# Twenty instead of eighteen megabytes of expert matrices loaded ahead of the expert stage

## The edit

One more down matrix of the first quad (expert 1's) is loaded ahead, in two halves of 1 MB, into two places used this once: `blk(12, 2)` (the last two blocks of the arena) and the second half of `gm`, which held `merged` and holds the output at the end. The first half is issued behind the first up group's quarters, the second behind the first quad's down matrix 0, when the trunk's last projection is done. The tables that lay in `blk(12)` and `blk(13)` (`pos`, `wts`, `silu`, `hid`) go over tiles of the trunk that are no longer read. All later matrices move on by one ring place, so SyncE's loop is cut at another point: each turn begins behind the sixth matrix of a quad, and the first six of quad 1 are loaded ahead of the loop, the earliest of them against `first_done` 3 and `group_done` 1. The end of the last quad's loads is the same with other places.

```diff
@@ -217,9 +217,10 @@
         selw = sb("selw", [P, TT, QUAD, CAP], over="bkn", skip=256)
         selT = [sb(f"selT{b}", [P, T], over="bkn", skip=512 + 256 * b) for b in range(2)]
         scratch = sb("scratch", [P, 512], over="hT")
-        silu, hid = blk(13)[:, 0:512], blk(13)[:, 512:1024]
-        pos = blk(12)[:, 0:TT * NPOS].rearrange("p (t n) -> p t n", t=TT)
-        wts = blk(12)[:, 512:512 + TT * NPOS].rearrange("p (t n) -> p t n", t=TT)
+        silu = sb("silu", [P, HID], over="lora_up")
+        hid = sb("hid", [P, HID], over="gate_up")
+        pos = sb("pos", [P, TT, NPOS], over="poolw")
+        wts = sb("wts", [P, TT, NPOS], over="causal")
         lg = gate_up[:, 0:TT * 36].rearrange("p (t n) -> p t n", t=TT)
         rtmp = gate_up[:, TT * 36:]
         x2T = hT
@@ -231,12 +232,15 @@
         late_scan = sb("late_scan", [P, PIECE], over="bonus")
         chunk_place = [blk(0, 4), blk(4, 4), late_scan[:], blk(8, 4), slot(3), late_mixer[:], slot(0), slot(1)]
         early_place = slot(2)
+        early_half = [blk(12, 2), gm[:, 1].rearrange("p k t -> p (k t)")]
+        EARLY = 2
 
         full = ctx.enter_context(nc.semaphore("full"))
         drained = [ctx.enter_context(nc.semaphore(f"drained{b}")) for b in range(8)]
         loaded = [ctx.enter_context(nc.semaphore(f"loaded{n}")) for n in range(TRUNK_SLOTS)]
         chunk_in = [ctx.enter_context(nc.semaphore(f"chunk_in{n}")) for n in range(RING)]
         early_in = ctx.enter_context(nc.semaphore("early_in"))
+        half_in = [ctx.enter_context(nc.semaphore(f"half_in{n}")) for n in range(2)]
         SEMS = ("tri_ones_ok wts_ok x_in0 x_in1 par_in x_again quads_ok "
                 "table_ok out_done pool_chain ident_ok lora_in gateup_in "
                 "pool_in rw_in rb_in ones_ok masks_ok levels_ok dist_ok misc_ok rbcast_ok nf_in "
@@ -305,7 +309,7 @@
 
             if d == 0 and c == CHUNKS - 4:
                 return early_place, early_in, 16
-            r = c if d == 0 and c < RING else CHUNKS * d + c - 1
+            r = c if d == 0 and c < RING else CHUNKS * d + c - EARLY
             n = r % RING
             return chunk_place[n], chunk_in[n], j * 48 + 16 * (r // RING + 1) + (48 if n < 4 else 0)
 
@@ -353,6 +357,7 @@
             wait_drained(sp, "gg0", "gg1")
             first_quarter(2)
             first_quarter(3)
+            part_dma(sp, early_half[0], half_in[0], 2, 1, 0, 2, 0)
             sp.wait_ge(full, FULL["gB1b"])
             matrix(0, 0, 4, 0)
             sp.wait_ge(full, FULL["pB3"])
@@ -362,31 +367,42 @@
             matrix(0, 0, 7, 3)
             sp.wait_ge(full, FULL["wo3"])
             matrix(0, 0, 8, 0)
-            for e in range(1, QUAD):
-                sp.wait_ge(s["first_done"], e)
+            part_dma(sp, early_half[1], half_in[1], 2, 1, 2, 4, 0)
+            for e in (2, 3):
+                sp.wait_ge(s["first_done"], e - 1)
                 matrix(0, 0, 8 + e, e)
 
-            def quad_loads(j, d, first, last=False):
+            def load(j, d, c, first):
                 i = j * 2 + d
-                for c in range(CHUNKS - QUAD if last else CHUNKS):
-                    sp.wait_ge(s["group_done"], i * 3 + ((c + 4) // QUAD - 2 if c < RING else 1))
-                    matrix(j, d, c, sp.snap(first + c % QUAD, min_val=0, max_val=NE - 1))
-                if last:
-                    sp.wait_ge(s["group_done"], i * 3 + 1)
-                    for e in range(QUAD):
-                        place, arrived, _ = chunk_at(j, d, 8 + e // 2)
-                        part_dma(sp, place, arrived, 2, first + e, 0, 2, e % 2)
-                    for k in (2, 3):
-                        place, arrived, _ = chunk_at(j, d, 8 + k)
-                        for e in range(QUAD):
-                            part_dma(sp, place, arrived, 2, first + e, k, k + 1, e)
+                sp.wait_ge(s["group_done"], i * 3 + ((c + 4) // QUAD - 2 if c < RING else 1))
+                matrix(j, d, c, sp.snap(first + c % QUAD, min_val=0, max_val=NE - 1))
+
+            HEAD = 6
+            sp.wait_ge(s["first_done"], 3)
+            matrix(0, 1, 0, QUAD)
+            sp.wait_ge(s["group_done"], 1)
+            matrix(0, 1, 1, QUAD + 1)
+            sp.wait_ge(s["group_done"], 2)
+            for c in range(2, HEAD):
+                matrix(0, 1, c, QUAD + c % QUAD)
 
             sp.wait_ge(s["quads_ok"], 1)
             pairs = sp.value_load(pairs_i[0:1, 0:1], min_val=QUADS // 2 - 1, max_val=QUADS // 2 * ROUNDS - 1)
             with sp.Fori(0, pairs) as j:
-                for d in (1, 2):
-                    quad_loads(j, d, ((j * 2 + d) % QUADS) * QUAD)
-            quad_loads(pairs, 1, NE - QUAD, last=True)
+                for d, low, high in ((1, HEAD, CHUNKS), (2, 0, CHUNKS), (3, 0, HEAD)):
+                    for c in range(low, high):
+                        load(j, d, c, ((j * 2 + d) % QUADS) * QUAD)
+            last = NE - QUAD
+            for c in range(HEAD, RING):
+                load(pairs, 1, c, last)
+            sp.wait_ge(s["group_done"], (pairs * 2 + 1) * 3 + 1)
+            for e in range(QUAD):
+                place, arrived, _ = chunk_at(pairs, 1, 8 + e // 2)
+                part_dma(sp, place, arrived, 2, last + e, 0, 2, e % 2)
+            for k in (2, 3):
+                place, arrived, _ = chunk_at(pairs, 1, 8 + k)
+                for e in range(QUAD):
+                    part_dma(sp, place, arrived, 2, last + e, k, k + 1, e)
             sp.wait_ge(s["outd_ok"], 1)
             sp.wait_ge(s["outa_ok"], 1)
             sp.dma_start(out[0, 0:P, :], out_sb[:, 0, :]).then_inc(s["out_done"], 16)
@@ -907,13 +923,20 @@
 
             def down_group(j, d):
                 for e in range(QUAD):
+                    if d == 0 and e == 1:
+                        pe.wait_ge(half_in[0], 16)
+                        pe.wait_ge(half_in[1], 16)
+                        continue
                     _, arrived, count = chunk_at(j, d, 8 + e)
                     pe.wait_ge(arrived, count)
                 for k in range(HC):
                     for n in range(2):
                         for e in range(QUAD):
-                            w = chunk_at(j, d, 8 + e)[0].rearrange("p (k n c) -> p k n c", k=HC, n=2)
-                            mm = pe.matmul(ps[strip(e), 5 + n, :], hidT[:, k, strip(e)], w[:, k, n, :],
+                            if d == 0 and e == 1:
+                                w = early_half[k // 2].rearrange("p (k n c) -> p k n c", k=2, n=2)[:, k % 2, n, :]
+                            else:
+                                w = chunk_at(j, d, 8 + e)[0].rearrange("p (k n c) -> p k n c", k=HC, n=2)[:, k, n, :]
+                            mm = pe.matmul(ps[strip(e), 5 + n, :], hidT[:, k, strip(e)], w,
                                            start=(k == 0), stop=(k == HC - 1))
                 mm.then_inc(s["group_done"], 1)
 
@@ -958,7 +981,7 @@
                     gather(1, 7)
                 pe.wait_ge(s["hid_ok"], i + 1)
                 for k in range(HC):
-                    mm = pe.transpose(ps[:, 4, k * P:(k + 1) * P], hid.rearrange("p (c k) -> p k c", k=HC)[:, k, :], ident[:])
+                    mm = pe.transpose(ps[:, 4, k * P:(k + 1) * P], hid[:].rearrange("p (c k) -> p k c", k=HC)[:, k, :], ident[:])
                 mm.then_inc(s["hid_full"], 1)
                 pe.wait_ge(s["hidT_ok"], i + 1)
                 if more:
@@ -1170,7 +1193,7 @@
             def quad(j, d, b, more):
                 i = j * 2 + d
                 a.wait_ge(s["group_done"], i * 3 + 1)
-                a.activation(silu, ps[:, 4, :], ACT.Silu).then_inc(s["silu_ok"], 1)
+                a.activation(silu[:], ps[:, 4, :], ACT.Silu).then_inc(s["silu_ok"], 1)
                 if more:
                     gathered_copy(1 - b, i * 2 + 3, 6)
                     a.wait_ge(s["group_done"], i * 3 + 3)
@@ -1598,7 +1621,7 @@
                     weigh(n0)
                 v.wait_ge(s["silu_ok"], i + 1)
                 v.wait_ge(s["group_done"], i * 3 + 2)
-                v.tensor_tensor(hid, silu, ps[:, 5, :], ALU.mult).then_inc(s["hid_ok"], 1)
+                v.tensor_tensor(hid[:], silu[:], ps[:, 5, :], ALU.mult).then_inc(s["hid_ok"], 1)
                 if more:
                     selT_copy(1 - b, i + 2)
                     gathered_copy(1 - b, i * 2 + 4, 7)
```

## The computation

```python
def hier_moe(h, rg_w, rg_b, re_w, re_b, w1, w3, w2):      # w1, w3: (32, 1024, 512)  w2: (32, 512, 1024)
    ...                                                   # top-1 of 4 groups, top-2 of its 8 experts
    def expert_block(args):
        xb, e = args
        return (jax.nn.silu(xb @ w1[e]) * (xb @ w3[e])) @ w2[e]

    yb = lax.map(expert_block, (buf.reshape(nblk, blk, D), blk_e)).reshape(R, D)
    y = yb[dest] * w_s[:, None].astype(yb.dtype)
    out = jax.ops.segment_sum(y, tok_s, num_segments=T)
...
x = x + merged @ w_out[l]
h2 = rmsnorm(x, norm2_g[l])
x = x + hier_moe(h2, ...)
return rmsnorm(x, final_norm_g)
```

## Baseline

| | |
|---|---|
| time, median of 3 runs | 854.83 us (854.8 to 855.13) |
| the profiled execution's own time | 854.48 us |
| its span | 852.7 us |
| TensorE matmul busy | 666.7 us, 78% |
| VectorE / ScalarE busy | 172.3 us, 20% / 129.1 us, 15% |
| read from HBM | 243.20 MB |
| chain that ended last, by engine | PE 57%, DMA 35%, SyncE's queue 3% |

### Its profile

The page is one execution under the profiler, slowest core; times in us unless marked ns, Lnnn a source line. Parts: engine busy times, 40 slices in busy tenths (PEclk is TensorE's granted clock), DMA queues, the critical chain, the costliest instruction groups (busy, mean ns, idle before and its releaser), DMA issues.

```text
span 852.7 us, 9400 instructions
## 1 busy us (share of the span) xinstructions
PE 666.7 (78%) x4006; PEld 420.5 (49%) x4006; DVE 172.3 (20%) x349; ACT 129.1 (15%) x266; POOL 22.4 (3%) x69
## 2 busy tenths in 40 slices
PE   5999999999999999998954765666646647756655
PEld 4888866998888888845411321312213213213111
DVE  1247456324010033415410100100101001001002
ACT  2233042454100102013200000000000000000002
POOL 5400000000000000000000000000000000000000
PEclk9999999999998999999987887886978878878878
DMA  8923423000232515955899999999999999999993
GB/s 262 373 101 129 168 99 128 22 1 2 99 104 94 180 63 201 419 224 198 332 427 429 428 429 428 425 428 430 427 430 429 426 429 430 428 429 430 428 415 158
DMA packets 36539, 244.70 MB, mean 287 GB/s; under 512 B 2542, under 2 KB 3644, under 8 KB 24732
## 3 DMA queue, kind: packets, MB, share of 16 engines
q1 hardware_dynamic: 36044, 243.31, 70.1%
q0 software_dynamic: 464, 0.94, 0.4%
HBM read 243.20 MB, written 1.05 MB: 286 GB/s over the span
## 4 chain that ended last, share of the span: by engine, by line
PE 57%; DMA 35%; SPq 3%; issue 2%; DVE 2%; ACT 0%; ACTq 0%; POOL 0%; DVEq 0%; POOLq 0%
DMA ring<-in_exp_w_dram 35%; PE ps L497 26%; PE ps L892 8%; PE ps L807 3%; PE ps L916 3%; PE ps L657 2%; PE ps L646 2%; PE ps L629 2%; SPq L319 1%; SPq L314 1%; PE ps L613 1%; PE ps L599 1%; PE ps L904 1%; PE ps L873 0%; PE ps L824 0%
## 5 line engine op out<-in xcount | busy, mean ns | idle before, releaser
L892 PE MATMUL ps<-ring,xg 128*32 128x512 f32 x384 | 134.5, 713 | 60.1 <-DMA late_scan<-in_exp_w_dram 60.1
L497 PE MATMUL ps<-hT,ring 128*128 128x256 f32 x800 | 177.9, 384 | 0.1
L892 PE MATMUL ps<-arena,xg 128*32 128x512 f32 x336 | 127.4, 737 | 54.9 <-DMA ring<-in_exp_w_dram 54.9
L497 PEld LDWEIGHTS ps<-hT,ring 128*128 128x128 f32 x800 | 153.9, 193 | 23.0 <-issue 1.3
L892 PEld LDWEIGHTS ps<-ring,xg 128*32 128x32 f32 x384 | 31.1, 129 | 111.7 <-issue 111.7
L892 PEld LDWEIGHTS ps<-arena,xg 128*32 128x32 f32 x336 | 28.7, 133 | 99.9 <-issue 99.9
L916 PE MATMUL ps<-ring,hidT 128*32 128x512 f32 x160 | 62.4, 725 | 19.7 <-DMA late_scan<-in_exp_w_dram 18.8
L916 PE MATMUL ps<-arena,hidT 128*32 128x512 f32 x176 | 62.4, 717 | 17.7 <-DMA ring<-in_exp_w_dram 17.7
L892 PE MATMUL ps<-late_mixer,xg 128*32 128x512 f32 x128 | 69.7, 706 | 0.0
L892 PE MATMUL ps<-late_scan,xg 128*32 128x512 f32 x112 | 64.8, 744 | 0.0
L1601 DVE TENSOR_TENSOR arena<-arena,ps 128x512 f32<-128x512 f32 x8 | 5.5, 687 | 263.2 <-PE ps L892 263.2
(11 more groups left out here) (326 smaller groups left out, 780.8 us busy)
## 6 DMA issues: line engine op xcount, KB each, us to landing
ring<-in_exp_w_dram SPq DMA_DIRECT2D x34, 2048.0 KB, 19.3
arena<-in_exp_w_dram SPq DMA_DIRECT2D x32, 2048.0 KB, 19.2
ring<-in_w_in_dram SPq DMA_DIRECT2D x13, 2048.0 KB, 8.1
late_mixer<-in_exp_w_dram SPq DMA_DIRECT2D x11, 2048.0 KB, 23.9
late_scan<-in_exp_w_dram SPq DMA_DIRECT2D x11, 2048.0 KB, 28.1
ring<-in_w_branch_dram SPq DMA_DIRECT2D x3, 2048.0 KB, 7.8
arena<-in_exp_w_dram SPq DMA_DIRECT2D x12, 512.0 KB, 11.0
ring<-in_w_out_dram SPq DMA_DIRECT2D x2, 2048.0 KB, 7.7
```

The source lines that it names most:

```text
L497: mm = pe.matmul(b[:, i * T:(i + 1) * T], w[:, k, (c0 + i) * P:(c0 + i + 1) * P], rhs[:, k, :], start=(k == 0), stop=(k == nk - 1))
L892: mm = pe.matmul(ps[strip(e), 4 + g, :], xg[b][:, k, strip(e)], w[:, k, :], start=(k == 0), stop=(k == KD - 1))
```

## Timing with the edit

| | before | after |
|---|---|---|
| time, median of 4 runs | 854.89 us (854.8 to 855.13) | 848.38 us (848.27 to 849.24) |
| the profiled execution's own time | 854.48 us | 849.24 us |
| its span | 852.7 us | 847.5 us |
| TensorE matmul busy | 666.7 us | 665.9 us |
| read from HBM | 243.20 MB | 243.20 MB |

The account below looks back on a forecast made before the run. The prediction took the loads to bound the expert stage, at 428 GB/s. One matrix of 2.097 MB out of that stream saves 4.90 us: 854.83 - 4.90 = 849.9 us, with a range of 848.8 to 852.4 us.

Parts of the forecast that it names:

- The loads bound the expert stage, at 428 GB/s without a gap: In the expert stage the DMA engines stay busy at 428 GB/s while TensorE works 28.87 of 50 us.
- One matrix less in the stream is 4.90 us: In the expert stage's load stream, taking out one matrix of 2.097 MB at 428 GB/s saves 4.90 us.
- The stream's start doesn't move: The expert stage's loads still begin when the first up group's first quarter is done, after DMA idles 404 to 408 us.
- Both halves fit into idle time: Ahead of the stream, two halves of 2.45 us each fit: one issued at about 350 us, one over before 404 us.
- The rotated loop doesn't run the queue dry: In the expert stage's loop, about 9 us of work stands queued whenever new loads are issued, so the queue stays filled.
- the feared 1 us at each of 14 later hand-overs: In the expert stage, shifted issue order runs the queue dry at 14 later groups, giving 863.9 us; chance of slower 0.06.
- The sum, 849.9 us: For the whole kernel, 854.83 us less 4.90 us for the matrix taken out of the stream; moved tables cost nothing.

## Review

### Why the prediction was right, and which term was missing

The forecast was 849.9 us, with a range of 848.8 to 852.4 us; the measured 848.38 us is 1.5 us less than the forecast and 0.4 us below the range. The mechanism was right, and the sum left something out.

Main cause of the measured outcome: 2.097 MB leave a saturated stream of loads, which ends 4.7 to 4.8 us sooner after its start. With the extra matrix loaded late and all else of the change in place the kernel took 854.84 us, the same as the kernel before (854.89 us); loaded early it took 848.38 us. In the traces the stream, from its first load's issue to the last landing, takes:

| kernel | first load issued, us | last landing, us | stream, us | from there to the end of the span, us |
|---|---|---|---|---|
| before | 408.13 | 838.57 | 430.44 | 14.13 |
| homes of the tables alone | 408.25 | 838.85 | 430.60 | 14.25 |
| extra matrix loaded late | 407.96 | 838.29 | 430.33 | 14.01 |
| before, three extra matmuls in the last wait | 408.95 | 839.43 | 430.48 | 12.57 |
| one half loaded late | 408.68 | 836.77 | 428.09 | 12.53 |
| after, first profile | 407.64 | 833.30 | 425.66 | 14.20 |
| after, second profile | 408.21 | 833.93 | 425.72 | 12.57 |

- **The loads bound the expert stage, at 428 GB/s without a gap.** Right: the rate is 428 GB/s after as well, while TensorE works 33.13 of 50 us (600 to 650 us). The Trainium skill, page "DMA: Bandwidth & Descriptors", section "Where 436 GB/s comes from", puts the ceiling of the core's 16 ports at 435.2 GB/s; the trace agrees, with 426 to 430 GB/s in slices of 21.2 us from 424 to 805 us.
- **One matrix less in the stream is 4.90 us.** Right in mechanism and nearly in size: 430.44 to 425.66 us is 4.78 us, the second profile of the kernel after gives 4.72 us, and half the matrix gave 2.35 us.
- **The stream's start doesn't move.** Right: 407.64 and 408.21 us after, 408.13 us before, and from 407.96 to 408.95 us in the other rows. The spread is that of the trunk ahead of it, in two places. One block of 128 matmuls near 14 us takes 28.55 us in the kernel before, 28.07 and 27.63 us in the two profiles of the kernel after. And in the second of these the granted clock averages 0.57 from 396 to 400 us, where the first and the kernel before have 1.00, which costs it 1.2 us.
- **Both halves fit into idle time.** Right: the DMA engines go from 195 to 371 GB/s between 372 and 376 us and are all but still from 376 to 380 (8 GB/s); the second half runs from 400 to 404 us, and nothing moves from 404 to 408.
- **The rotated loop doesn't run the queue dry.** Right: with the loop rotated and the matrix loaded late the stream takes 430.33 us against 430.44 us before, and in the kernel after the DMA share is 1.01 (600 to 650 us). So the feared 1 us at each of 14 later hand-overs did not come. The count of 14 was not read from rows: in the code SyncE waits for `group_done` at three levels in each quad, 21 in the seven later quads.
- **The sum, 849.9 us.** This step missed a term. By taking 4.90 us off the median it held all that lies outside the stream for fixed. But the time between the last landing and the end is 14.0 to 14.3 or 12.5 to 12.6 us: the last 16 matmuls and the two behind them take 4.5 to 4.6 us where the granted clock falls to 0.50 (1.2 GHz) at the wait for the last piece or just behind it, and 3.0 us where it is still 1.00 (2.4 GHz). With three extra matmuls put into that wait in the kernel before, the profile showed 3.0 and 12.57 us. The Trainium skill, page "TensorE: Matmul & The Clock Gate", section "HAM oscillation — how this bites in real kernels", tells of the same pattern, matmuls that restart at the lower clock after a wait for a load. The trace agrees in the kernel before, with 0.50 of the clock on the matmuls behind the wait and 1.00 some 4 us later, and not in the second profile of the kernel after, where the clock behind the same wait was 1.00.

The measured 6.5 us between the medians is therefore 4.8 us of stream and about 1.7 us of something else, for which the 1.6 us of the tail and the 1.2 us at the end of the trunk are the candidates. The interval of that first timing, 5.0 to 6.9 us, leaves the stream's 4.8 us just outside. Timed a second time beside 23 executions of the kernel before, the kernel after was 4.1 to 6.6 us faster (ratio 0.9937, 0.9923 to 0.9952), which holds it. An execution after with the shorter tail (848.25 us) set against one before with the longer (854.48 us) gives 6.2 us; the first profiles, both with the longer tail, give 854.48 - 849.24 = 5.24 us, of which 0.49 us is the trunk's earlier end. That tail and trunk explain the whole rest of the medians was not shown, as the timed executions leave no trace. Some of the kernel before ran at 852.2 to 852.8 us; the profiled one with the shorter tail (12.57 in place of 14.13 us) would be at 854.48 - 1.56 = 852.9 us, an estimate that no profile has tested.

### What to carry to other kernels

Where loads saturate the DMA engines from one instant to the end, the price of a load is its bytes over the stream's rate (here 4.7 to 4.8 us for 2.097 MB at 428 GB/s), and the gain from loading ahead is that price for every byte that fits into idle transfer time before the instant. Free memory for it by moving small tables over dead ones, and check two things in the trace: that the idle time really stands ahead of the stream, and that the load issued at each hand-over still has others in front of it. Gains of half a per cent are read from the stretch itself in two profiles, since the ends of the executions differ by a third of that gain (1.6 us) for other reasons.

### What the runs showed of the hardware

The granted clock can fall late. In one execution of the kernel after it read 1.00 through two microseconds in which TensorE ran no matmul (831.30 to 833.30 us) and for the first half microsecond of work behind them, and from 834.30 to 837.30 us it was 0.50 while TensorE was busy without a gap. In the kernel before it fell within the last half microsecond of the same wait, and in another execution of the kernel after it did not fall there at all. The same program thus ended 14.20 or 12.57 us behind its last load.

The end of the trunk shows it once more: in both executions of the kernel after TensorE was busy for 2.34 of the 4 us from 392 to 396 us and for all of the next 4 us, where one had a mean clock of 1.00 and the other of 0.57.
